# S5 chunks of eight instead of four tokens, and the attention reciprocal as exp(-ln)

## What was changed

The chunk length LC goes from 4 to 8: twice as many powers, input and output weights and kernel taps, and half as many positions in each scan and each rotation table. In attention, the reciprocal on VectorE becomes a logarithm and an exponential of its negative on ScalarE. The core of the diff:

```diff
-                    p.op('dve', lambda e, dn=dn, lo=lo, hi=hi: e.reciprocal(dn.t[lo:hi, :], dn.t[lo:hi, :]), reads=[dn.b], writes=[dn.b])
+                    p.op('act', lambda e, dn=dn, lo=lo, hi=hi: e.activation(dn.t[lo:hi, :], dn.t[lo:hi, :], AF.Ln), reads=[dn.b], writes=[dn.b])
+                    p.op('act', lambda e, dn=dn, lo=lo, hi=hi: e.activation(dn.t[lo:hi, :], dn.t[lo:hi, :], AF.Exp, scale=-1.0), reads=[dn.b], writes=[dn.b])
...
-            for k in range(2, 5):
+            for k in range(2, LC + 1):
...
-            for _ in range(2):
+            for _ in range(3):
...
-            Ec = sbt(st, "s5Ec", [128, 8, 128], F32)
-            Es = sbt(st, "s5Es", [128, 8, 128], F32)
+            Ec = sbt(st, "s5Ec", [128, 8, 64], F32)
+            Es = sbt(st, "s5Es", [128, 8, 64], F32)
...
-            CwP = sbt(st, "s5CwP", [128, 5, 8, 2, 32], F32)
...
+            CwP = sbt(st, "s5CwP", [128, LC + 1, 8, 2, 32], F32)
...
-            BP = sbt(st, "s5BP", [128, 4, 2, 2, 4, 32], F32)
-            Win = sbt(st, "s5Win", [128, 2, 2, 4, 128], BF16)
-            Mw = sbt(st, "s5Mw", [128, 2, 4, 32], BF16)
-            Wout = sbt(st, "s5Wout", [128, 8, 4, 2, 32], BF16)
+            BP = sbt(st, "s5BP", [128, LC, 2, 2, 4, 32], F32)
+            Win = sbt(st, "s5Win", [128, 2, 2, LC, 128], BF16)
+            Mw = sbt(st, "s5Mw", [128, 2, LC, 32], BF16)
+            Wout = sbt(st, "s5Wout", [128, 8, LC, 2, 32], BF16)
...
-            Wk_ = [[sbt(st, f"s5w{j}_{i}", [128, 2, 128], F32) for i in range(3)] for j in range(NS)]
-            Hb = [sbt(st, f"s5hb{j}", [128, 2, 132], BF16) for j in range(NS)]
-            Esg = sbt(st, "s5Esg", [128, 8, 2, 128], F32)
+            Wk_ = [[sbt(st, f"s5w{j}_{i}", [128, 2, 64], F32) for i in range(3)] for j in range(NS)]
+            Hb = [sbt(st, f"s5hb{j}", [128, 2, 68], BF16) for j in range(NS)]
+            Esg = sbt(st, "s5Esg", [128, 8, 2, 64], F32)
...
-            py = [pst(st, f"s5py{i}", [128, 4, 128]) for i in range(2)]
+            py = [pst(st, f"s5py{i}", [128, LC, 64]) for i in range(2)]
...
-                    for k in range(5):
+                    for k in range(LC + 1):
...
-                    for s_ in range(4):
-                        k = 3 - s_
+                    for s_ in range(LC):
+                        k = LC - 1 - s_
...
-                p.op('act', lambda e: e.activation(Wout.t[:].rearrange("p x t r h -> p t x r h"), CwP.t[:, 1:5, :, :, :], AF.Identity), reads=[CwP.b], writes=[Wout.b])
+                p.op('act', lambda e: e.activation(Wout.t[:].rearrange("p x t r h -> p t x r h"), CwP.t[:, 1:LC + 1, :, :, :], AF.Identity), reads=[CwP.b], writes=[Wout.b])
...
-                        for s_ in range(4):
+                        for s_ in range(LC):
...
-                    for tau in range(4):
+                    for thf in range(LC // 4):
+                        for tq in range(4):
+                            tau = thf * 4 + tq
+                            for ql in range(4):
+                                tix = d_ * 4 + ql
+                                for ri in range(2):
+                                    p.op('pe', lambda e, d_=d_, tau=tau, tq=tq, ql=ql, tix=tix, ri=ri, us=slice(d_ * 32 + Q * 4, d_ * 32 + Q * 4 + 4): e.matmul(
+                                        pk.t[:, tq * 4 + ql, :], Bz.t[:, ri, us, :, :].rearrange("p q a b -> p (q a b)"), CwP.t[:, tau, tix, ri, :],
+                                        start=(ri == 0), stop=(ri == 1)), reads=[Bz.b, CwP.b], writes=[pk.b])
                         for ql in range(4):
-                            tix = d_ * 4 + ql
-                            for ri in range(2):
-                                p.op('pe', lambda e, d_=d_, tau=tau, ql=ql, tix=tix, ri=ri, us=slice(d_ * 32 + Q * 4, d_ * 32 + Q * 4 + 4): e.matmul(
-                                    pk.t[:, tau * 4 + ql, :], Bz.t[:, ri, us, :, :].rearrange("p q a b -> p (q a b)"), CwP.t[:, tau, tix, ri, :],
-                                    start=(ri == 0), stop=(ri == 1)), reads=[Bz.b, CwP.b], writes=[pk.b])
-                    for ql in range(4):
-                        p.op('dve', lambda e, d_=d_, ql=ql: e.tensor_copy(Mw.t[32 * ql:32 * ql + 32, d_, :, :], pk.t[32 * ql:32 * ql + 32, ql:16:4, :]), reads=[pk.b], writes=[Mw.b])
+                            p.op('dve', lambda e, d_=d_, ql=ql, thf=thf: e.tensor_copy(Mw.t[32 * ql:32 * ql + 32, d_, thf * 4:thf * 4 + 4, :], pk.t[32 * ql:32 * ql + 32, ql:16:4, :]),
+                                 reads=[pk.b], writes=[Mw.b])
...
-                while n < 128:
+                while n < 64:
...
-                        for t_ in range(4):
+                        for t_ in range(LC):
```

More of the change, by code:

```diff
@@ L835, in s5_layer @@
         Bz = sbt(S, "s5Bz", [128, 2, 64, 2, 16], F32)
-        PW = sbt(S, "s5PW", [128, 5, 2, 64], F32)
+        LC = 8
+        PW = sbt(S, "s5PW", [128, LC + 1, 2, 64], F32)
         PRM4 = sbt(S, "s5prm4", [128, 3, 64], F32)
@@ L981, in s5_layer @@
             return
-        LC = 4
         with ExitStack() as st:
             yacc = sbt(st, "s5yacc", [128, T // 2], F32)
-            Ec = sbt(st, "s5Ec", [128, 8, 128], F32)
-            Es = sbt(st, "s5Es", [128, 8, 128], F32)
+            Ec = sbt(st, "s5Ec", [128, 8, 64], F32)
+            Es = sbt(st, "s5Es", [128, 8, 64], F32)
             wc = sbt(st, "s5wc", [128, 8], F32)
@@ L991, in s5_layer @@
             wt2 = sbt(st, "s5wt2", [128, 8], F32)
-            et1 = sbt(st, "s5et1", [128, 8, 64], F32)
-            et2 = sbt(st, "s5et2", [128, 8, 64], F32)
+            et1 = sbt(st, "s5et1", [128, 8, 32], F32)
+            et2 = sbt(st, "s5et2", [128, 8, 32], F32)
             hp = sbt(st, "s5hp", [128, 8, 2], F32)
@@ L1015, in swap2 @@
                 apl = [list(a_) for a_ in b1.ap]
-                return bass.AP(b1.tensor, b1.offset, [apl[0], [-128, 2], apl[-1]])
+                return bass.AP(b1.tensor, b1.offset, [apl[0], [-64, 2], apl[-1]])
             def bc2(ap2):
@@ L1133, in front_pe @@
                                 p.op('pe', lambda e, ps_=ps_, ri=ri, s_=s_, ql=ql, d_=d_, ncn=ncn, r_=rhs_all[ql][s_]: e.matmul(
-                                    ps_.t[:, ri * 128:ri * 128 + ncn], Win.t[32 * ql:32 * ql + 32, d_, ri, s_, :], r_, start=(s_ == 0), stop=(s_ == 3), tile_position=(32 * ql, 0)),
+                                    ps_.t[:, ri * 128:ri * 128 + ncn], Win.t[32 * ql:32 * ql + 32, d_, ri, s_, :], r_, start=(s_ == 0), stop=(s_ == LC - 1), tile_position=(32 * ql, 0)),
                                     reads=[Win.b, nT.b], writes=[ps_.b])
```

## The program it belongs to

```
p = softmax([sink, q.k_ctx, q.k_window])          # attention: exp, sum, divide
# S5, for each direction, group g of 64, state p of 64:
dt   = exp(log_dt); abar = exp(a_re*dt) * (cos(a_im*dt) + i sin(a_im*dt))
h[t] = abar * h[t-1] + bbar @ u[t]                # scan over 256 context and 4096 latent tokens
y[t] = Re(c @ h[t]) + d * u[t]                    # both directions added
o    = glu(gelu(y))
```

## The kernel as it stood

| what | before |
|---|---|
| median of 2 executions | 8531.22 us (8485.52 to 8576.91) |
| profiled execution, its own time | 8501.73 us |
| span of its slowest core | 8499.6 us |
| busy share PE / DVE / ACT / POOL | 50% / 34% / 24% / 16% |
| S5 scans L1187, 128 columns, in 5200 to 7400 us | 351.6 us, mean 548 ns |
| S5 scans L1187, 64 columns, same stretch | 35.7 us, mean 348 ns |
| granted TensorE clock in that stretch | 0.50 to 0.52 |
| ACT exponential in attention, 128x512 | 597 ns |

### Profiler output for the unedited kernel

How to read it: one execution, slowest core, us unless ns; L and a number is a source line. 1 busy time by engine, 2 the same in 40 slices (tenths; PEclk the granted TensorE clock), 3 DMA queues, 4 the chain that set the end, 5 groups by cost and what they waited for, 6 DMA issues and landing times.

```text
span 8499.6 us, 100474 instructions; the slowest of 8 cores (8481.9 to 8499.6 us)
## 1 busy us (share of the span) xinstructions
PE 4290.3 (50%) x30615; PEld 2797.8 (33%) x30743; DVE 2869.8 (34%) x5940; ACT 2049.9 (24%) x5659; POOL 1330.9 (16%) x1688
## 2 busy tenths in 40 slices
PE   8935567566666076767650133232223222344777
PEld 6712222244444055545440022122112212113554
DVE  1221146400000111111111276776686686411111
ACT  0013334200000022222224232342342342201222
POOL 0000000000000100000000133333343343330000
PEclk7666778778787588888875555555555555566777
DMA  3321100133332500000011100000000000252000
GB/s 120 122 69 37 38 19 10 57 99 101 102 98 81 176 26 25 23 28 21 31 35 55 26 1 4 3 1 3 3 1 3 3 3 2 80 168 79 21 21 25
DMA packets 148259, 386.96 MB, mean 46 GB/s; under 512 B 54648, under 2 KB 68496, under 8 KB 141584
## 3 DMA queue, kind: packets, MB, share of 16 engines
q10 hardware_dynamic: 73904, 190.02, 6.9%
q1 hardware_dynamic: 73824, 190.52, 6.8%
HBM read 315.21 MB, written 65.27 MB: 45 GB/s over the span
## 4 chain that ended last, share of the span: by engine, by line
PE 44%; DVE 14%; ACT 12%; DMA 12%; issue 10%; POOL 5%; ACTq 1%; DVEq 1%; SPq 0%; POOLq 0%
PE p_fpg L743 6%; PE p_fpu L746 6%; PE p_fpd L759 6%; DMA s_STb<-ST 3%; DVE s_s5w L1187 3%; PE p_pm L336 3%; PE p_pQ L637 3%; PE p_s5pk L1071 3%; ACT s_nTf L418 2%; PE p_pP L634 2%; POOL s_s5w L1152 2%; PE p_pOo L659 2%; PE p_pg L350 2%; ACT s_nTb L418 1%; PE p_pf L473 1%
## 5 line engine op out<-in xcount | busy, mean ns | idle before, releaser
L743 PE MATMUL p_fpg<-s_nTf,s_Wg 128*128 128x256 bf16 x4400 | 636.8, 293 | 115.7 <-ACT s_nTf L418 115.7
L746 PE MATMUL p_fpu<-s_nTf,s_Wu 128*128 128x256 bf16 x4400 | 623.9, 289 | 0.0
L749 DVE TENSOR_TENSOR s_actT<-s_sg,p_fpu 128x256 bf16<-128x256 f32 x550 | 231.8, 421 | 1009.0 <-PE p_fpg L743 772.7
L743 PEld LDWEIGHTS p_fpg<-s_nTf,s_Wg 128*128 128x128 bf16 x4400 | 459.0, 105 | 200.9 <-issue 121.6
L759 PE MATMUL p_fpd<-s_Wd,s_actT 128*128 128x512 bf16 x2150 | 504.5, 397 | 27.9 <-DVE s_actT L749 26.3
L1133 PE MATMUL p_s5pS<-s_s5nT,s_s5Win 32*128 32x128 bf16 (+1 forms) x3584 | 165.9, 282 | 691.0 <-ACT s_s5w L1145 689.7
L746 PEld LDWEIGHTS p_fpu<-s_nTf,s_Wu 128*128 128x128 bf16 x4400 | 457.1, 104 | 77.1
L1217 PE MATMUL p_s5py<-s_s5hb,s_s5Wout 128*32 128x128 bf16 x2048 | 152.4, 295 | 609.7 <-ACT s_s5hp L1203 575.1
L763 POOL TENSOR_TENSOR s_ho<-s_hx,s_ftm 128x512 f32<-128x512 f32 x100 | 126.2, 1262 | 2104.5 <-DVE s_ftm L761 2104.5
L416 PE MATMUL p_ftp<-s_identb,s_fxn 128*128 128x128 bf16 x400 | 50.5, 306 | 788.5 <-DVE s_fxn L414 788.5
L1187 DVE TENSOR_TENSOR_SCAN s_s5w<-s_s5prm,s_s5ini,s_s5w 128x128 f32<-128x128 f32 x768 | 401.3, 547 | 79.9 <-ACT s_s5ini L1172 35.9
(11 more groups left out here) (279 smaller groups left out, 7768.3 us busy)
## 6 DMA issues: line engine op xcount, KB each, us to landing
s_CTb<-CT SPq DMA_DIRECT2D x64, 512.0 KB, 4.6
s_STb<-ST ACTq DMA_DIRECT2D x64, 512.0 KB, 4.0
s_Wk<-mod_w ACTq DMA_DIRECT2D x24, 1024.0 KB, 5.1
s_Wk<-mod_w SPq DMA_DIRECT2D x24, 1024.0 KB, 5.0
s_hx<-Hs SPq DMA_DIRECT2D x25, 512.0 KB, 4.1
s_hx<-Hs ACTq DMA_DIRECT2D x25, 512.0 KB, 3.2
s_fst<-ffn_w_gate SPq DMA_DIRECT2D x16, 704.0 KB, 5.1
s_fst<-ffn_w_gate ACTq DMA_DIRECT2D x16, 704.0 KB, 5.4
```

Source lines behind the costliest of these rows:

```text
L743: p.op('pe', lambda e, a=a, k=k, fc=fc, nT=nT: e.matmul(a.t[:, :], Wg.t[:, k, fc * 128:(fc + 1) * 128], nT.t[:, k, :], start=(k == 0), sto ...
L746: p.op('pe', lambda e, b=b, k=k, fc=fc, nT=nT: e.matmul(b.t[:, :], Wu.t[:, k, fc * 128:(fc + 1) * 128], nT.t[:, k, :], start=(k == 0), sto ...
```

## Measured

Slower: a run takes 5.7% more time than it did.

The changed kernel took 9059.8 us in the median of 11 executions (8888.27 to 9205.91); the kernel before took 8580.44 us in the median of its 10. The ratio is 1.0566, with a 95% interval of 1.0459 to 1.0672: slower, by about 480 us.

A forecast was written before the change was run, and what follows sets the result against it. The prediction saw no single bound, so each touched stage had its own. From 8531 us it added 608 for the S5 build, took off 310 for the blocks and added 10 for attention: about 8835 us, range 8720 to 8970.

The forecast's parts named there:

- the S5 build: S5 loop, tables built before each group's blocks: chunk length eight adds 76 us a group, +608 us in all.
- +33.4 for the products: S5 build, products of powers: steps of 2.09 us go from 18 to 34, +33.4 us a group.
- about +16 for the transposes: S5 build: transposes go from 16 to 32 per group, about +16 us a group.
- +27.4 for the f32 matmuls: S5 build: f32 matmuls go from 128 to 256 per group, +27.4 us a group.
- The blocks: S5 loop, 14 blocks per group: step falls from 13.83 to 11.2 us, held by ScalarE's carry chain; 310 us saved.
- The step that failed: Attention: reciprocal leaves VectorE, ScalarE gets two more 0.6 us passes and waits for the last sum; +0 to +20 us.
- The range's top: Whole kernel: 8970 us, the upper end of the forecast, meant for ScalarE switching between functions.
- The way to the other side: Build's extra work overlapped or at full clock, blocks at 9 us, attention gaining 100: near 8400 us; faster had chance 0.04.

## Looking back

### Why the prediction was right in direction and wrong in size

The forecast was 8835 us, 304 above the 8531 known then, with a range up to 8970; the kernel took 9059.8, and about 480 us more than before, whose median over more executions is 8580.4.

The main cause of the loss: the S5 build. Chunks of eight double the powers, the transposes and the f32 matmuls that each of the eight groups makes before its blocks, in a chain that nothing overlaps. The build went from 104.2 to 179.4 us a group, 8 x 75.2 = 602 us in all. With only the build's work put back to that of chunks of four, and all else at eight, the S5 groups fell from 2798.4 to 2155.9 us, below the 2467.4 of the kernel before. The forecast had +76 us a group, 608 in all, and its terms were right: +33.4 for the products (measured +33.9), about +16 for the transposes (about 8 in each of the two directions), +27.4 for the f32 matmuls (two more runs of 13.7).

The blocks: the forecast was a step of 11.2 us instead of 13.83, held by ScalarE's single-column chain, and a gain of 310 us. The step is 11.19 us between inner blocks, and leaving out half of that chain took another 201.5 us off the stage, so the mechanism is the forecast's. The gain was less, 602 - 332.5 = 269 us or 33.7 a group, where the forecast had 39. It is also made up otherwise than forecast: the 13 steps from block to block did not gain 2.6 us each. In the group read step by step, four inner steps gained 10.0 us together, four steps between blocks without outputs 13.7 (13.43 to 10.0 us each), and the other five, at the ends of a direction and around its context block, 10.0. Halving the positions halved neither: a scan of 64 takes 0.35 us where one of 128 took 0.55, and a column costs ScalarE the same at any chunk length. In the S5 stage as a whole the forecast was +298 and the measurement +332.5.

The step that failed: "In attention ... I put this near zero, +0 to +20". The stage became 154 us longer (463.2 to 617.4), and with the logarithm and exponential alone, chunks still at four, it again took 616.6 us. The forecast saw both the added passes and that ScalarE must wait for the last sum in order, but it put no price on the wait, which is 178.5 us over the 68 head groups, and none on what TensorE's clock does when TensorE waits along. TensorE now pauses between all of the 68 groups (for 1.0 to 4.0 us, with the logarithm and exponential alone), where the kernel before paused long only where a store stood in ScalarE's queue (16 times, 5.7 to 8.7 us). With a pause in each short head group the clock was at the lower level, 1.2 GHz, in most of the group, and came back to 2.4 GHz near its end or not at all: the stage's mean went from 0.85 to 0.64, and a score matmul from 386 to 603 ns in the median. The same matmuls took 127.6 us longer (467.0 instead of 339.4 us of TensorE's time), and TensorE was idle for 25.9 us more. Filling the pauses with ten matmuls of no use each, with the order of ScalarE's work left as it was, raised the clock to 1.00 and brought the stage from 616.6 to 482.7 us. This lies 19.5 us above the kernel before, next to the forecast's upper bound of 20, but only by chance: the clock was 1.00 there against 0.85, and ScalarE's stops behind stores, 110.9 us in the kernel before, were nearly gone, neither of which the forecast had. Put later in ScalarE's order, with the stores put later too, the same logarithm and exponential gave a stage of 351.5 us and a kernel at 0.983 (0.975 to 0.991) of the time before.

The Trainium skill, page "TensorE: Matmul & The Clock Gate", section "HAM oscillation — how this bites in real kernels", says that a loop whose every turn makes TensorE wait pays the slow restart in every turn instead of once. This trace agrees: mean clock 0.64 with a pause in each group, 1.00 with the pauses filled.

The range's top was meant for ScalarE changing between functions. It did not: in the changed kernel a logarithm starts at 1400.92 us, its exponential at 1401.64 and the next score exponential at 1402.18, with 0.63 us of work each, which leaves no gap for such a change. The Trainium skill, page "ScalarE: Activation LUTs", section "Table sets: the hidden batching unit", says that one set holds both functions and needs one load; the trace agrees.

The way to the other side that the forecast named had attention gaining 100 us. The change as made did not, but its work in a better order, stores included, did (112 us below the kernel before).

### What to carry to other kernels

When work moves to an engine that runs in order, ask where in its queue the work stands and what it waits for there, and not only how long it takes: the same 136 instructions made a stage 154 us longer behind a wait, and, one step later and with the stores behind them, left it 112 us shorter. If that wait makes TensorE pause in every turn of a short loop, price the turn at the lower clock as well as at the upper one. Before a chunk length is raised, add up what is built once per group, which grows with it, against what runs per block; and look at the block's single-column work, which does not shrink.

### What the runs showed that was not expected

Work of no use can pay for itself: 680 matmuls of 512 columns, 160 us of TensorE's time, shortened a stage of 616.6 us by 134 us through the clock. And in the S5 groups the granted clock was 0.50 both with TensorE busy 27% of the stage (673.4 of 2467.4 us) and with it busy 46% (1285.2 of 2800 us), even while it ran 64 f32 matmuls without a gap for 13.7 us, or, with half of the start chain, small bf16 matmuls for the whole 9.7 us of a block; the much greater share of matmuls did not raise it. Why was not tried.
